# Sixteen attention heads: dividing the softmax sums out of the value product by head pairs, with probabilities as the stationary operand, in a new written order of steps

## The diff under test

The scaling of the probabilities goes out of `ratio`, which now makes only the reciprocals; `turn` waits for the exponential (or, for mLSTM heads, the gated score) instead. In `pv` the turned probabilities become the stationary operand and the values the moving one, so the product comes out as tokens x features, one head in each 128 columns of bank 3. For every pair of heads a new step `ys` on VectorE multiplies the product by the reciprocals into `YTT`, and a new step `yt` transposes it (two 128x128 transposes) into the other half of bank 3, from which the copies, squares and subtractions read as before. In the HGRN stage `ho` of the last group frees its two banks for the next claimant after the first of its two `hq` steps. The texts of the order are new in all stages; below only the lines of TensorE's order around the heads are shown. The entries of the new steps in the tables of each engine are left out.

```diff
@@ -344,7 +344,7 @@
         out += [(later(step, "hp", g, NL - 1, on="V"), 0.0)]
         out += [(later(step, "hc", g, on="TS", banks=(2,)), 0.7),
                 (later(step, "ho", g, on="T", banks=(0, 1), readers="S",
-                       read_in=("hq", g, pieces(g, HGRN_GROUPS)[-1][0])), 1.0)]
+                       read_in=("hq", g, 0)), 1.0)]
         out += [(later(step, "hq", g, p, on="S"), 0.0) for p, _ in pieces(g, HGRN_GROUPS)]
         out += [(later(step, "hz", g, on="V"), 0.0)]
         if more:
@@ -445,10 +445,11 @@
         if 1 <= n <= HEADS:
             step("turn", n - 1, on="TS", banks=(2,))
         if n >= 2:
-            if n % 2 == 0:
-                step("pv", n - 2, on="T", banks=(3,))
-            else:
-                step("pv", n - 2, on="TS" if FOX < n - 2 < FOX + ML else "TSV", banks=(3,), opens=False)
+            step("pv", n - 2, on="T", banks=(3,), opens=n % 2 == 0)
+            if n % 2:
+                t = (n - 2) // 2
+                step("ys", t, on="V")
+                step("yt", t, on="TS" if FOX // 2 <= t < (FOX + ML) // 2 else "TSV", banks=(3,), opens=False)
         if n == 12:
             step("mlz", on="V")
             step("mln", on="TSV", banks=(0,), readers="V")
@@ -476,118 +477,118 @@
 ORDER_T = """
...
-first:val:0:1 first:val:1:0 score:1 score:2 grow:4 val:1:0 turn:0 val:0:1 turn:1 score:4 score:3 pv:0 pv:1 turn:2
-first:val:1:1 turn:3 score:6 score:5 pv:2 pv:3 turn:4 val:1:1 turn:5 score:7 score:8 turn:6 pv:4 pv:5 turn:7 score:9
-score:10 turn:8 pv:6 pv:7 turn:9 score:11 score:12 turn:10 pv:8 pv:9 score:13 mln turn:11 ada:5:0 ada:5:1 pv:10 pv:11
-turn:12 adat:4 score:15 score:14 turn:13 out2:0:0 turn:14 pv:12 pv:13 turn:15 adat:5 pv:14 pv:15 out2:1:0
-xt:5:2 adat:11 ff:0 ff:1 ff:2 ff:3 ff:4 ff:6 ff:5 ff:7 ff:9 ff:8 ff:10 ff:12 ff:11 ff:13 ff:14 ff:15 ff:16 ff:18 ff:17
...
+first:val:0:1 score:0 grow:4 first:val:1:0 score:2 score:1 turn:0 val:0:1 turn:1 score:3 score:4 pv:0 turn:2 pv:1
+val:1:0 yt:0 turn:3 score:5 score:6 turn:4 pv:2 pv:3 first:val:1:1 turn:5 yt:1 val:1:1 pv:4 pv:5 turn:6 score:7
+score:8 yt:2 turn:7 score:9 turn:8 pv:6 pv:7 score:10 yt:3 turn:9 score:11 pv:8 pv:9 score:12 yt:4 turn:10 score:13
+mln pv:10 turn:11 ada:5:0 ada:5:1 adat:4 pv:11 turn:12 score:15 turn:13 score:14 yt:5 out2:0:0 pv:12 pv:13 turn:14
+yt:6 turn:15 adat:5 pv:14 pv:15 yt:7 out2:1:0 first:out2:1:1 first:out2:0:1 out2:0:1 out2:1:1 ada:10:0 ada:10:1
+ada:11:0 adat:10 xt:5:0 xt:5:1 ada:11:1 xt:5:3 xt:5:2 adat:11 ff:0 ff:1 ff:2 ff:3 ff:5 ff:4 ff:6 ff:7 ff:8 ff:9 ff:10
...
 """
...
@@ -803,6 +804,7 @@
         CV2 = A2.take(2, 2 * T)
         WGW = place("WGW", wg_at, [P, 2 * KC * NG + P], F32R)
         GTR = CV2[:, 0, 0:T]
+        YTT = CV2[:, 1, 0:T]
         GA, GB, NLS, GCC = A2.take(NT, NG), A2.take(NT, NG), A2.take(NT, NG), A2.take(NT, NG)
         GRC = A2.take(NT, FOX + ML)
         MX, SM, RI, EM = A2.take(HEADS, 2), A2.take(HEADS, 2), A2.take(HEADS, 2), A2.take(ML, 2)
@@ -1302,7 +1304,10 @@
                 mm(o[:, P:3 * P], Q2[r:r + HD, q, P:T], Q2[r:r + HD, k, :]).then_inc(tensor_done, 1)
 
             def t_turn(step, h):
-                pe.wait_ge(vector_done, vector_at("ratio", h))
+                if FOX <= h < FOX + ML:
+                    pe.wait_ge(vector_done, vector_at("score", h))
+                else:
+                    pe.wait_ge(scalar_done, scalar_at("score", h))
                 for j in range(3):
                     last = pe.transpose(PS[:, 2, j * P:(j + 1) * P], SC[:, h % 2, j * P:(j + 1) * P], ident)
                 last.then_inc(tensor_done, 1)
@@ -1310,20 +1315,27 @@
             def t_pv(step, h):
                 pe.wait_ge(scalar_done, scalar_at("turn", h))
                 pe.wait_ge(scalar_done, scalar_at("val", h // 8, 1))
-                _, _, r, vcol, _ = head(h)
-                o = PS[r:r + HD, 3, :]
+                _, _, _, vcol, _ = head(h)
+                o = PS[:, 3, h % 2 * P:(h % 2 + 1) * P]
                 pt = PTT[:, h % 2, :]
-                mm(o[:, 0:P], V2[:, 0, vcol:vcol + HD], pt[:, 0:P])
-                mm(o[:, P:T], V2[:, 0, vcol:vcol + HD], pt[:, P:2 * P], stop=False)
-                mm(o[:, P:T], V2[:, 1, vcol:vcol + HD], pt[:, 2 * P:3 * P], start=False).then_inc(tensor_done, 1)
+                mm(o[:, 0:HD], pt[:, 0:P], V2[:, 0, vcol:vcol + HD])
+                mm(o[:, HD:P], pt[:, P:2 * P], V2[:, 0, vcol:vcol + HD], stop=False)
+                mm(o[:, HD:P], pt[:, 2 * P:3 * P], V2[:, 1, vcol:vcol + HD], start=False).then_inc(tensor_done, 1)
+
+            def t_yt(step, t):
+                pe.wait_ge(vector_done, vector_at("ys", t))
+                for c in range(NT):
+                    last = pe.transpose(PS[:, 3, T + c * P:T + (c + 1) * P], YTT[:, c * P:(c + 1) * P], ident)
+                last.then_inc(tensor_done, 1)
 
             def t_mln(step):
-                pe.wait_ge(scalar_done, scalar_at("pv", FOX + ML - 1))
+                for t in range(FOX // 2, (FOX + ML) // 2):
+                    pe.wait_ge(scalar_done, scalar_at("yt", t))
                 mm(PS[:, 0, :], bd64, SQ2[:, 0, :]).then_inc(tensor_done, 1)
 
             def t_out2(step, n, part):
                 pe.wait_ge(vector_done, vector_at("mln"))
-                pe.wait_ge(vector_done, vector_at("pv", FOX - 1 if part == 0 else HEADS - 1))
+                pe.wait_ge(vector_done, vector_at("yt", FOX // 2 - 1 if part == 0 else HEADS // 2 - 1))
                 tokens(step, part, y_tile, KC).then_inc(tensor_done, 1)
 
             def t_ff(step, j):
@@ -1342,7 +1354,7 @@
                      "out": t_out, "pl": t_pl, "xt": t_xt, "gate": t_gate, "f": unit1, "q1": unit1, "z1": unit1,
                      "i": t_i, "ada": t_ada, "adat": t_adat, "hd": t_hd, "hm": t_hm, "hc": t_hc, "ho": t_ho,
                      "hr": t_hr, "gates": t_gates, "feat": t_feat, "val": t_val, "qn": t_qn, "gcol": t_gcol,
-                     "grow": t_grow, "score": t_score, "turn": t_turn, "pv": t_pv, "mln": t_mln, "out2": t_out2,
+                     "grow": t_grow, "score": t_score, "turn": t_turn, "pv": t_pv, "yt": t_yt, "mln": t_mln, "out2": t_out2,
                      "ff": t_ff, "down": t_down}
             pe.wait_ge(gpsimd_done, gpsimd_at("setup"))
             for _ in range(6):
@@ -1701,15 +1713,14 @@
                     act.wait_ge(tensor_done, tensor_at("pv", h - 2))
                 fn(PTT[:, h % 2, :], PS[:, 2, 0:3 * P], ACT.Copy).then_inc(scalar_done, 1)
 
-            def s_pv(h):
-                act.wait_ge(tensor_done, tensor_at("pv", h))
-                t = h // 2
+            def s_yt(t):
+                act.wait_ge(tensor_done, tensor_at("yt", t))
                 if FOX // 2 <= t < (FOX + ML) // 2:
                     a = t - FOX // 2
-                    fn(SQ2[:, 0, a * T:(a + 1) * T], PS[:, 3, 0:T], ACT.Square)
-                    fn(YML[:, a, :], PS[:, 3, 0:T], ACT.Copy).then_inc(scalar_done, 1)
+                    fn(SQ2[:, 0, a * T:(a + 1) * T], PS[:, 3, T:2 * T], ACT.Square)
+                    fn(YML[:, a, :], PS[:, 3, T:2 * T], ACT.Copy).then_inc(scalar_done, 1)
                     return
-                fn(YH[:, t, :], PS[:, 3, 0:T], ACT.Copy).then_inc(scalar_done, 1)
+                fn(YH[:, t, :], PS[:, 3, T:2 * T], ACT.Copy).then_inc(scalar_done, 1)
 
             def s_mln():
                 act.wait_ge(tensor_done, tensor_at("mln"))
@@ -1727,7 +1738,7 @@
                      "xt": s_xt, "first": s_first, "gate": s_gate, "ada": s_ada, "lb": s_lb, "f": s_f, "q1": s_q1,
                      "z1": s_z1, "i": s_i, "hc": s_hc, "hq": s_hq,
                      "hr": s_hr, "rms": s_rms, "rma": s_rma, "rmt": s_rmt, "feat": s_feat, "qn": s_qn, "ga": s_ga, "gb": s_gb, "val": s_val,
-                     "gm": s_gm, "score": s_score, "turn": s_turn, "pv": s_pv, "mln": s_mln, "ff": s_ff}
+                     "gm": s_gm, "score": s_score, "turn": s_turn, "yt": s_yt, "mln": s_mln, "ff": s_ff}
             table = None
             for step in order["S"]:
                 wanted = next((t for t, kinds in TABLES.items() if step.kind in kinds or step.name in kinds), table)
@@ -2280,17 +2291,23 @@
                     dve.wait_ge(vector_done, vector_at("score", h))
                     link(stt(RI[:, h, :], SM[:, h, :], -1.0, SM[:, h, :], ALU.mult, ALU.max))
                     link(tt(RI[:, h, :], RI[:, h, :], EM[:, h - FOX, :], ALU.max))
-                    link(dve.reciprocal(RI[:, h, :], RI[:, h, :]))
-                else:
-                    dve.wait_ge(scalar_done, scalar_at("score", h))
-                    link(dve.reciprocal(RI[:, h, :], SM[:, h, :]))
-                s = SC[:, h % 2, :]
-                for c in range(NT):
-                    last = ts(s[:, rows(c)], s[:, rows(c)], RI[:, h, c:c + 1], None, ALU.mult)
-                last.then_inc(vector_done, 1)
+                    dve.reciprocal(RI[:, h, :], RI[:, h, :]).then_inc(vector_done, 1)
+                    return
```

(94 more changed lines are left out.)

125 lines of the change are left out of this document (28 added, 97 removed).

## The program it belongs to

```python
# the forget-gate and MoBA heads
p = jax.nn.softmax(s, axis=-1)
out = jnp.einsum('bhqk,bhkd->bhqd', p, v)
# the mLSTM heads
num = (inter[..., None] * jnp.einsum('bhcde,bhcje->bhcjd', cs, qc)
       + jnp.einsum('bhcjs,bhcsd->bhcjd', smat, vc))
den = inter * jnp.einsum('bhce,bhcje->bhcj', ns, qc) + smat.sum(-1)
hout = num / jnp.maximum(jnp.abs(den), jnp.exp(-m_j))[..., None]
...
y_ml = _from_heads(_rms(h_ml)) * ml_h_g.astype(jnp.float32) * jax.nn.sigmoid(mo)
# all
return jnp.concatenate([_from_heads(y_fox), y_ml, _from_heads(y_moba)], axis=-1)
```

## Where the time went without the edit

| | |
|---|---|
| time, median of 3 runs | 1037.1 us (1036.44 to 1039.84) |
| profiled execution: time | 1038.47 us |
| profiled execution: span | 1036.7 us |
| TensorE matmul busy | 1016.7 us, 98% of the span |
| TensorE weight loads busy | 897.0 us, 87% |
| VectorE busy | 718.1 us, 69% |
| ScalarE busy | 508.8 us, 49% |
| granted TensorE clock, mean | 0.997 |
| DMA | 181.44 MB, 175 GB/s on average |

### Profiler output for the unedited kernel

The page is one execution under the profiler, slowest core; times in us unless marked ns, Lnnn a source line. Parts: engine busy times, 40 slices in busy tenths (PEclk is TensorE's granted clock), DMA queues, the critical chain, the costliest instruction groups (busy, mean ns, idle before and its releaser), DMA issues.

```text
span 1036.7 us, 21071 instructions
## 1 busy us (share of the span) xinstructions
PE 1016.7 (98%) x9120; PEld 897.0 (87%) x9120; DVE 718.1 (69%) x1049; ACT 508.8 (49%) x590; POOL 0.5 (0%) x7
## 2 busy tenths in 40 slices
PE   9999999999999999999999999989998999999998
PEld 7999999999875798989898887669975779999986
DVE  6898946698448656867786856855887775655544
ACT  6764444463253552554555343565767553343331
POOL 0000000000000000000000000000000000000000
PEclk9999999999999999999999999999999999999999
DMA  8454333334227663525343544865523447454541
GB/s 357 164 185 163 123 128 130 135 139 163 83 99 287 258 225 111 202 102 186 123 164 123 188 180 180 341 266 218 201 110 123 152 172 286 162 208 159 192 175 41
DMA packets 26298, 181.44 MB, mean 175 GB/s; under 512 B 3040, under 2 KB 3296, under 8 KB 4960
## 3 DMA queue, kind: packets, MB, share of 16 engines
q1 hardware_dynamic: 25056, 174.66, 45.5%
q10 hardware_dynamic: 1152, 5.45, 1.3%
HBM read 179.04 MB, written 1.05 MB: 174 GB/s over the span
## 4 chain that ended last, share of the span: by engine, by line
PE 91%; DVE 4%; DMA 2%; ACT 2%; issue 1%; POOL 0%; ACTq 0%; POOLq 0%; DVEq 0%
PE PS L916 87%; DMA RAW<-wst 2%; PE PS L1157 1%; PE PS L1079 1%; DVE WL L1814 1%; ACT WH L1386 1%; DVE block L2289 0%; DVE layer_ln L2138 0%; PE PS L1006 0%; DVE block L2274 0%; PE PS L1196 0%; PE PS L1307 0%; ACT block L1694 0%; ACT block L1688 0%; DVE block L2269 0%
## 5 line engine op out<-in xcount | busy, mean ns | idle before, releaser
L1814 DVE TENSOR_TENSOR WL<-RAW,WH 128x2048 fp32r<-128x2048 f32 (+1 forms) x138 | 312.1, 2272 | 137.7 <-ACT WH L1386 137.5
L916 PE MATMUL PS<-XTH,WH 128*128 128x256 f32 x1392 | 404.1, 290 | 0.5 <-issue 0.5
L916 PE MATMUL PS<-XTL,WH 128*128 128x256 f32 x1392 | 394.4, 283 | 0.0
L916 PE MATMUL PS<-XTH,WL 128*128 128x256 f32 x1392 | 394.3, 283 | 0.0
L1386 ACT ACTIVATE WH<-RAW 128x2048 fp32r<-128x2048 f32 x138 | 260.8, 1899 | 236.7 <-PE PS L916 223.9
L916 PEld LDWEIGHTS PS<-XTH,WH 128*128 128x128 f32 x1392 | 267.3, 192 | 4.4 <-issue 2.8
L916 PEld LDWEIGHTS PS<-XTL,WH 128*128 128x128 f32 x1392 | 267.5, 192 | 2.5 <-issue 2.4
L916 PEld LDWEIGHTS PS<-XTH,WL 128*128 128x128 f32 x1392 | 267.4, 192 | 0.0
L916 PE MATMUL PS<-WH,YH 128*128 128x512 f32 x224 | 90.0, 402 | 0.0
L916 PE MATMUL PS<-WH,YL 128*128 128x512 f32 x224 | 87.3, 390 | 0.0
L916 PE MATMUL PS<-WL,YH 128*128 128x512 f32 x224 | 87.2, 389 | 0.0
(11 more groups left out here) (293 smaller groups left out, 1082.4 us busy)
## 6 DMA issues: line engine op xcount, KB each, us to landing
RAW<-wst SPq DMA_DIRECT2D x162, 1024.0 KB, 4.9
LNW<-lnrow ACTq DMA_DIRECT2D x3, 1024.0 KB, 7.9
RAW<-wst SPq DMA_DIRECT2D x4, 512.0 KB, 5.7
layer<-xt SPq DMA_DIRECT2D x2, 512.0 KB, 5.3
XR<-x ACTq DMA_DIRECT2D x1, 1024.0 KB, 6.8
out<-X SPq DMA_DIRECT2D x4, 256.0 KB, 2.3
CST<-cst ACTq DMA_DIRECT2D x1, 640.0 KB, 8.7
PT<-pt SPq DMA_DIRECT2D x1, 512.0 KB, 5.5
```

The lines of the kernel that those rows point to most:

```text
L916: return pe.matmul(o, lhsT, rhs, start=start, stop=stop)
L1814: tt(WL[:, i % RAW_RING, 0:n], RAW[:, i % RAW_RING, 0:n], as_float(WH[:, k % SPLIT_RING, 0:n]), ALU.subtract).then_inc(vector_done, 1)
```

## Measured

About level: a run takes 0.32% more time than it did.

| | before | changed |
|---|---|---|
| time, median of 13 runs each | 1037.58 us | 1041.29 us (1039.04 to 1043.53) |
| ratio | | 1.0032, 95% interval 1.0023 to 1.0041 |
| span of the profiled execution | 1036.7 us | 1038.9 us |

The changed kernel is slower by about 0.3%. The time lies above the forecast range of 1031 to 1040 us, and it moved to the other side.

What follows compares the result with a forecast made beforehand. TensorE, busy 98% of the span, was taken as the bound. The terms -3.2 - 0.9 - 1.0 + 0.2 + 1.9 + 1.0 sum to -2.0 us, giving 1035.2 us, range 1031 to 1040 us.

Steps and rivals of the forecast that it cites:

- Step 1: Heads: scalings leave the way from scores to transposes; waits on scaling -3.2 us, on the copy -0.9, emptied pipe -1.0.
- an emptied pipe: Heads: the gaps in which TensorE's pipe runs empty around the waits should go, about 1 us won.
- Step 2: Value product in the heads: still 96 instructions, stationary side 64 to 128 columns, moving 128 to 64; plus 0.2 us.
- Step 3: Behind the value product: 16 new transposes in 8 pairs, plus 1.9 us; last heads' scaling waits and later bank, plus 1 us.
- a later bank: Heads: the bank goes back one round trip later; with the last pairs' waits for their scaling, plus 1 us.
- Step 4: All stages: the new written order may shorten or lengthen waits outside the heads by 2 us; taken as zero.
- The rival: Transposes and waits cost more than scalings, new order adds a slab wait: 1041 us; slower by over 0.3% had chance 0.13.

## Review

### Why the prediction was wrong

The prediction was 1035.2 us, 2 us faster than the 1037.1 us that were known of the kernel before, with 1031 to 1040 us as the range; measured were 1041.29 us against 1037.58 us, ratio 1.0032.

**The main cause.** In the stretch with the sixteen heads TensorE got 4.96 us more work (131.19 to 136.15 us; a matmul's work is the time from its start to the next start) and lost only 2.43 us of idle time (4.89 to 2.46 us), so the stretch grew by 2.53 us, from 136.08 to 138.61 us. The new work is 2.02 us of new transposes, 1.67 us more in the value product and 1.65 us more in the scores, less 0.38 us elsewhere.

Three kernels give the way from one to the other. In the kernel before with the scaling of the probabilities left out and nothing in its place the stretch took 132.74 us, 3.34 us less than before. With the changed product, the scaling behind it and the new order, but without the 16 transposes that turn the product back, it took 136.97 us, which is 4.23 us more. The transposes then add 1.64 us (the kernel without them also has its scaling wait until the product scaled before it has been read, a wait that the changed kernel does not have). Of the 4.23 us, 1.81 us are work of the scores, 1.53 us work of the product, 0.68 us idle time and the rest work of other steps. One part was shown by itself: the kernel before, with only two pairs of neighbouring scores set apart as in the new order, took 0.89 us more for the stretch (136.97 us, ratio 1.0016). That 1.64 and 0.89 us add up to 2.53 us is chance, since the win of 3.34 us is in that difference too; how the rest of the 4.23 us splits was not measured.

**Step 1: taking the scaling off the way to the transposes removes 3.2 us of waits and 1.9 us beside them.** The direction was right, the size was too big. With the scaling left out and nothing in its place the stretch fell by 3.34 us (ratio 0.9966), where the forecast had 5.1 us. Idle time fell from 4.89 to 1.87 us: the 3.2 us of waits on the scaling went whole. The 1.9 us beside them did not. The forecast took 0.9 of the 1.4 us of waits on the copy of the turned probabilities as gone, without a reason, and these waits stood at 1.6 us; of the 1 us for an emptied pipe some 0.3 us came, as work that fell from 131.19 to 130.87 us. In the changed kernel itself, with other waits in their place, 2.43 us of idle time went.

**Step 2: the value product costs 0.2 us more with its operands exchanged.** As a term for TensorE's work this was too small. The product's own work grew by 1.67 us, from 8.99 to 10.66 us, as one row of the timeline shows at once (12 instructions in 1.45 us, before in 1.15 us). But with the operands put back in the changed kernel the stretch stayed at 138.70 us: the product's work fell by 0.97 us, and that of the steps beside it rose by 1.19 us. Part of the old form's speed was that two heads' products overlapped when they stood side by side, 1.07 us for two against 0.77 us and more for each alone, and the new order had pulled two pairs of products apart as well: even with the operands put back the product's work was 9.69 us, 0.70 us above before. So in the new order the form itself was neutral, and in the old one it was not tried.

**Step 3: 16 transposes at 0.12 us, plus 1 us of waits and a later bank.** The first figure was good: TensorE's work in them is 2.02 us, forecast 1.9 us. The waits came out as forecast too, 1.0 us in two waits, the longer, of 0.7 us, in front of the last pair's transposes, whose scaling nothing hides. The sum of the two was not what they were worth: leaving the transposes out gave 1.64 us and not 2.9 us, since the work fell by 1.73 us only and other waits, the longest 0.8 us, took the places of those that went.

**Step 4: the written order counts nothing.** This step failed. For the stages ahead of the heads it holds: with the old order put back there the changed kernel kept its ratio (1.0031), and the new order there alone gave the kernel before 0.9999. But the order inside the heads was read only for waits. A head's scores are query times key over 64 of the 128 partitions, and the two heads of a neighbouring pair lie in different halves, so eight matmuls for two heads took 0.93 us where four for one head took 0.92 us. The rows for that stood in the timeline of before, as x8 against x4. The new order has the scores of heads 9 and 10, and of 11 and 12, apart, and their work rose from 8.81 to 10.46 us without one instruction more. Setting them side by side again in the changed kernel brought only one overlap back and 0.17 us of the stretch, because the second score of the other pair came too late to overlap, its bank being read last by a VectorE step that the unchanged order of VectorE has later, and because most of the freed time went into waits. An overlap needs its place in the order of the other engines too.

**The sum.** For the stretch the forecast was -2.0 us and the measurement +2.53 us, 4.53 us apart. Of that, 1.65 us is work of the scores, which the forecast did not have at all, 1.47 us work of the product beyond its 0.2 us, and 1.67 us idle time that did not go (4.1 us net were forecast, 2.43 us went); the remaining terms come to -0.26 us. So no single term turned the sign: some two thirds of the miss are work that the new order and the exchanged product gave TensorE, and about one third is waits that were counted as won.

**The rival.** The prediction named as the strongest way to the slower side that the transposes and their waits cost more than the scalings did and that the new order adds a wait for a weight slab, with 1041 us. The time is that one, by luck; the mechanism is another. The transposes were worth 1.64 us with their waits and the scalings 3.34 us, the largest slab wait stayed at 3.5 us, and the new order of the stages ahead of the heads cost nothing that the times show (ratio 0.9999).

**What stays open.** The profiled spans differ by 2.2 us, the medians by 3.7 us, the means by 3.2 us (1041.42 and 1038.21 us). Some 0.3 us of that lies outside the span: the time is 2.11 us longer than the span on average in the changed kernel, and 1.81 us in 22 runs of the one before. Over the runs of both kernels the mean granted clock goes from 0.992 to 0.998, and the span goes with it: for the kernel before 1034.6 to 1035.5 us at 0.998 and 1037.4 to 1038.7 us at 0.992 to 0.995. The mean over the runs was 0.9949 for the changed kernel and 0.9961 for the one before (22 runs in the later comparison), which at the slope of those runs is some 0.7 us. Variants with either order had means between 0.995 and 0.997, so nothing here ties the clock to the change. The exchanged product in the old order, and the new order of the heads with the old product, were not measured by themselves.

### What to carry to other kernels

When a written order changes, list which neighbours were side by side in the old one and which are in the new, and look in the timeline whether they overlapped: matmuls on different halves of the partitions took the time of one here only while nothing stood between them. When a wait is taken off a chain, price it by a run with the step left out, and count waits on another releaser as staying unless there is a reason (3.34 us came of 5.1 us here, and 1.4 us of waits on a copy became 1.6 us). And where TensorE is the bound, work that is moved from VectorE's path onto TensorE has to be paid from the idle time alone, which here was 4.9 us of 136 us.

### What the runs showed of the hardware

- Two matmuls of 64 rows on different halves of the partitions start 13 to 14 ns apart and run together (8 instructions in 0.93 us, 4 in 0.92 us). Products with 64 stationary columns into different halves of the output partitions overlap in part: the second head's start 0.28 us behind the first's, and then the starts of the two alternate 53 to 57 ns apart where one head alone has 109 ns (12 instructions in 1.07 us to the next start, 6 in 0.77 to 0.80 us). The Trainium skill has both forms on the page "TensorEngine Tiling (Array Packing)", section "Tiling Modes", as tiles that run in parallel. The trace agrees, fully for the scores and in part for the products.
- A matmul's cost lay partly in its neighbours here. The load of the product's stationary operand took 192 ns with 128 columns and 137 ns with 64, and with the narrow product (64 columns) a transpose group next to it took 0.45 to 0.48 us, with the wide one 0.35 to 0.43 us.
- Ahead of 690 us TensorE waits about 3.5 us for a weight slab, in the kernel before as in the changed one, and the granted clock falls to its lower level (1.2 of 2.4 GHz) during that wait or just behind it, but not alike in every execution. In 680 to 700 us the mean was 0.91 in the profiled run before (lower for 3.4 us) and 0.83 in the changed one (lower for 6.9 us); three of the seven variants, one with the changed heads and two with those of before, had no such fall there, after waits of 2.95 to 3.72 us. The same eight matmuls took 1.06 us at the upper level and 1.94 us at the lower one. As an estimate from these numbers, a fall more or less makes one to two us in a single run, which is a reason to compare stretches cut at the same matmuls and not only spans. Before, and then changed:

```profile
680.00:700.00 20.00, 16.52 (x124) 11.62 (x123) 11.93 (x27) 13.26 (x23) 0.00 (x0) 0.91 0.67 263
...
688.43 1.06 PE L916 MATMUL PS<-RAW,SCZ 128*32 128x512 f32 x8 [3.48 <-DMA RAW<-wst]
```

```profile
680.00:700.00 20.00, 16.45 (x119) 11.27 (x112) 12.09 (x30) 11.82 (x20) 0.00 (x0) 0.83 0.68 277
...
686.87 1.94 PE L918 MATMUL PS<-RAW,SCZ 128*32 128x512 f32 x8 [3.54 <-DMA RAW<-wst]
```
